# A two-block transformer kernel: one product for index key and weights, residual in the accumulators, unread products in TensorE's waits

## The diff under test

- Index key and index weights become one product with 40 rows. ScalarE copies rows 32 to 39 to `wiT`; after the projection `qc0`, TensorE transposes them to tokens in a new job `wi`, and ScalarE drains that.
- In layer 1's experts, banks 0 to 3 are set by a product of the identity with `xres` instead of zeros, and VectorE multiplies each down product with the gate row while draining it to `ye` (ScalarE did that drain). At the end ScalarE squares the banks straight from the accumulators, and VectorE makes the output from them.
- In both layers, the clearing of banks 1 and 2 moves behind the ranking products.
- Products that nobody reads (`unread`) are put in front of some of TensorE's waits.
- In layer 0's mixer the first output product of the second token tile is cut in two, three convolution taps move behind the first result, and ScalarE's early `Sqrt` moves ahead of its wait.

```diff
+UNREAD_TURNS = {(0, 1): 6, (2, 0): 10, (2, 1): 4}
...
+            def unread(dst, n):
+                for _ in range(n):
+                    pe.matmul(dst.rearrange("p (a n) -> p a n", n=P), ones[:, :], spread(ident[:, :], 1, dst.shape[1] // P), start=True, stop=True,
+                              skip_group_check=True)
             def norm2(nth):
                 for t in range(TT):
+                    if (nth, t) in UNREAD_TURNS:
+                        unread(B(4)[:, t * P:t * P + P], UNREAD_TURNS[nth, t])
...
             over_channels("ln_mu", "u_ready", abx[3])
-            out_part(0, AB_OUT, 6, landed2, mixT, ROW1[:1])
+            out_part(0, AB_OUT, 6, landed2, mixT, ROW1[:1], 0, 2)
             over_channels("ln_var", "uq_ready", abx[4])
+            out_part(0, AB_OUT, 6, landed2, mixT, ROW1[:1], 2, 4)
             out_part(0, AB_OUT, 6, landed2, mixT, ROW1[1:])
+            unread(B(OWN_BANK["ln_mu"]), 2)
...
                 def clear(banks):
                     for b in banks:
-                        pe.matmul(B(b), zeros, xres[:, 0, 0:512], start=True, stop=True, skip_group_check=True)
-                pe.wait_ge(m["zero_ready"], i + 1)
+                        c = 512 * (b % 2)
+                        pe.matmul(B(b), ident[:, :] if i == 1 else zeros, xres[:, b // 2, c:c + 512], start=True, stop=True, skip_group_check=True)
+                if i == 0:
+                    pe.wait_ge(m["zero_ready"], 1)
                 clear((3,))
                 pe.wait_ge(m["exp_in"], 2 * i + 1)
-                clear((0, 1, 2))
+                clear((0,))
                 pe.wait_ge(m["sel_ready"], i + 1)
...
                 pe.matmul(B(5)[:, NE:2 * NE], earlier[:, :], sel_e[:, 1, :], start=False, stop=True).then_inc(m["rank_ps"], 1)
+                clear((1, 2))
...
             for k in range(DT):
-                pe.matmul(b[0:32, 0:S], w[:, k, 256:288], hT[:, k, :], start=(k == 0), stop=(k == DT - 1))
-            for t in range(TT):
-                for k in range(DT):
-                    last = pe.matmul(b[:, S + 8 * t:S + 8 * t + 8], hT[:, k, t * P:t * P + P], w[:, k, 288:296], start=(k == 0), stop=(k == DT - 1))
+                last = pe.matmul(b[0:40, 0:S], w[:, k, 256:296], hT[:, k, :], start=(k == 0), stop=(k == DT - 1))
             filled2(last)
+            def index_weights():
+                drained2("ki")
+                b = job2("wi")
+                for t in range(TT):
+                    last = pe.transpose(b[:, 8 * t:8 * t + 8], wiT[0:8, t * P:t * P + P], ident[0:8, 0:8])
+                filled2(last)
...
             mixed(2)
+            drained2("gate1b")
+            unread(B(OWN_BANK["gate1a"]), 2)
             mixed(3)
...
+            act.activation(orec[:, 0:1], lnsq, ACT.Sqrt)
             act.wait_ge(s2["job_filled"], JOB2["ln_mu"] + 1)
             stand(act, s2["job_drained"])
-            act.activation(orec[:, 0:1], lnsq, ACT.Sqrt)
...
-                        down(pr, 0)
-                        down(pr, 1)
+                        if i == 0:
+                            down(pr, 0)
+                            down(pr, 1)
...
+                if i == 1:
+                    for t in range(TT):
+                        k = NORM_STAT[4] + t
+                        act.wait_ge(m["last_scatter"], 4 * (before + n) + 2 * t + 1)
+                        act.activation(region(1024 * t, 1024), bank[:, 2 * t:2 * t + 2, :].rearrange("p b n -> p (b n)"), ACT.Square,
+                                       accum_out=stat[:, k % len(STATS), 0:1]).then_inc(s2["stat_ready"], 1)
...
-            conv_b(high, 16, 25)
+            conv_b(high, 16, 22)
             drained("ab9")
             dve.tensor_tensor(mixT[:, 0:4, :], abx[1][:, :, :], abx[0][:, :, :], ALU.mult).then_inc(s2["y_ready"], 1)
-            conv_b(high, 25, 30)
+            conv_b(high, 22, 30)
...
+                def gated_outputs(pr):
+                    if i == 1:
+                        for hf in range(2):
+                            c = slice(512 * hf, 512 * hf + 512)
+                            dve.wait_ge(m["y_filled"], 2 * pr + hf + 3)
+                            dve.tensor_tensor(ye[:, c], (G, U)[hf], gbc2[:, c], ALU.mult).then_inc(m["y_drained"], 1)
...
+                if i == 1:
+                    dve.wait_ge(s2["final_in"], 16)
+                    for t in range(TT):
+                        k = n_stat[0]
+                        n_stat[0] += 1
+                        dve.wait_ge(s2["rstd_ready"], k + 1)
+                        dve.scalar_tensor_tensor(out_sb[:, t, :], both(t), rstd[:, k % len(STATS), 0:1], fin_g, ALU.mult, ALU.mult).then_inc(s2["o_ready"], 1)
+                    return n
```

More of the change, by code:

```diff
@@ L80 @@
 JOBS2 = (["ab%d" % i for i in range(10)] + ["gate0a", "gate0b"]
-         + ["ln_mu", "ln_var", "qi", "ki", "qc0", "rel0", "rel1", "qc1", "rel2", "rel3", "kc0", "rel4", "rel5", "kc1", "rel6", "rel7", "vc0", "vc1"]
+         + ["ln_mu", "ln_var", "qi", "ki", "qc0", "wi", "rel0", "rel1", "qc1", "rel2", "rel3", "kc0", "rel4", "rel5", "kc1", "rel6", "rel7", "vc0", "vc1"]
          + ["qd0", "qd1", "kd0", "oc0", "kd1", "vd0", "oc1", "vd1", "cm0", "cm1", "od00", "od01", "gate1a", "gate1b", "cm2", "cm3"])
@@ L406, in first_and_second_block @@
         wix = region(7424, 16).rearrange("p (t h) -> p t h", t=TT)
+        wiT = region(6656, 256)
         top8 = region(7440, 16).rearrange("p (t n) -> p t n", t=TT)
@@ L791, in _ @@
                     first_tables2()
-                if n in (NORM_STAT[1] + 1, NORM_STAT[3] + 1):
+                if n == NORM_STAT[1] + 1:
                     own.do(pool.memset(zeros, 0.0))
@@ L1467, in _ @@
                 projection(nm, unit)
+                if nm == "qc0":
+                    index_weights()
                 if heads:
@@ L1811, in _ @@
                 act.activation(kiT[32 * r:32 * r + 32, :], b[0:32, 0:S], ACT.Copy)
-            out2(act.activation(wix[:, :, :], b[:, S:S + 16].rearrange("p (t h) -> p t h", t=TT), ACT.Copy))
+            out2(act.activation(wiT[0:8, :], b[32:40, 0:S], ACT.Copy))
             def relevance(h):
@@ L1851, in _ @@
                 projected(nm)
+                if nm == "qc0":
+                    b = j2("wi")
+                    out2(act.activation(wix[:, :, :], b[:, 0:16].rearrange("p (t h) -> p t h", t=TT), ACT.Copy))
                 for h in heads:
@@ L1885, in _ @@
             moe(1, n0)
-            first_squares(1)
         @block.vector
@@ L2678, in moe @@
                 n = dve.value_load(passes_i[i][0:1, 0:1], min_val=1, max_val=4)
+                if i == 1:
+                    dve.wait_ge(s2["gate_row_drained"], 2)
                 def masked_in(h0, h1):
@@ L2725, in quad @@
                         dve.sem_inc(m["p_ready"], 1)
+                    gated_outputs(2 * it)
                     chunks[3]()
@@ L2730, in quad @@
                     chunks[5]()
+                    gated_outputs(2 * it + 1)
                     mo.wait()
@@ L2768, in moe @@
                     dve.sem_inc(m["p_ready"], 1)
+                if i == 1:
+                    dve.wait_ge(s2["final_in"], 16)
[5 more added lines that the diff above has]
+                    return n
                 dve.wait_ge(s2["gate_row_drained"], i + 1)
                 updated(2 * i + 2, lambda t, hf: dve.wait_ge(m["last_scatter"], 4 * (before + n) + 2 * t + hf), scratch,
-                        scaled_second if i == 0 else finished, None, True)
+                        scaled_second, None, True)
                 return n
[L2774 to L2778, removed]
             n0 = moe(0, True, 0)
```

## The program it belongs to

```
# layer 0 mixer: two convolutions, then one output projection
y_a = gate_b * conv3(gate_c * x_a)
y_b = silu(layernorm(conv31(val_b * sigmoid(glu_gate)) + bias))
x = x + g1 * (concat([y_a, y_b]) @ w_out)

# layer 1 mixer: the index scores that choose 64 keys of each query
q_c, k_c, v_c, q_idx, k_idx, w_idx, q_d, k_d, v_d = split_cols(h @ w_in, sizes)
#   q_idx: 8 heads x 32;  k_idx: 32 columns;  w_idx: 8 columns
rel   = einsum('bqhd,bsd->bqhs', q_idx, k_idx)
score = einsum('bqhs,bqh->bqs', relu(rel), w_idx) * scale_idx

# both layers: 32 experts, the best 2 of each token
h = modulate(rmsnorm(x, norm_g), sh2, sc2)
x = x + g2 * hier_moe(h, ...)      # (silu(xb @ w_gate[e]) * (xb @ w_up[e])) @ w_down[e], times the token's gate
# after layer 1
return rmsnorm(x, final_norm_g)
```

## Baseline

| what | before |
|---|---|
| median of 3 runs | 2002.57 us (2001.15 to 2003.13) |
| the profiled execution: its own time, its span | 2000.23 us, 1998.5 us |
| TensorE products busy | 1945.2 us (97%) |
| VectorE, ScalarE, GpSimd busy | 1027.9, 369.7, 122.8 us |
| mean granted TensorE clock | 0.99 of full |
| HBM read over the span | 296 GB/s |
| HBM read in the expert loop, 1600 to 1960 us | 427 GB/s |
| chain that ended last: TensorE, VectorE | 86%, 8% |

### One profiled run, no edit

The page is one execution under the profiler, slowest core; times in us unless marked ns, Lnnn a source line. Parts: engine busy times, 40 slices in busy tenths (PEclk is TensorE's granted clock), DMA queues, the critical chain, the costliest instruction groups (busy, mean ns, idle before and its releaser), DMA issues.

```text
span 1998.5 us, 21703 instructions
## 1 busy us (share of the span) xinstructions
PE 1945.2 (97%) x8110; PEld 1074.1 (54%) x8110; DVE 1027.9 (51%) x1945; ACT 369.7 (18%) x775; POOL 122.8 (6%) x217
## 2 busy tenths in 40 slices
PE   8999999999999999899999999989999999999997
PEld 5557666545676658554444344447765444344442
DVE  3456875445586759776678686752544011011102
ACT  2421001033100010131111111111332211111111
POOL 1122210011121100000000000000000000000000
PEclk9999999999999999989999999999999999999999
DMA  7437876334587851659999999993254999999995
GB/s 264 156 127 256 297 290 256 141 126 169 180 291 287 304 211 43 256 231 410 426 428 428 425 427 427 427 352 127 85 205 193 407 428 427 426 428 426 426 427 233
DMA packets 113351, 593.14 MB, mean 297 GB/s; under 512 B 17767, under 2 KB 22374, under 8 KB 85990
## 3 DMA queue, kind: packets, MB, share of 16 engines
q1 hardware_dynamic: 99430, 541.48, 67.5%
q0 software_dynamic: 13824, 50.34, 7.1%
HBM read 590.74 MB, written 1.05 MB: 296 GB/s over the span
## 4 chain that ended last, share of the span: by engine, by line
PE 86%; DVE 8%; issue 2%; DMA 1%; POOL 1%; ACT 1%; DVEq 0%; SPq 0%; POOLq 0%; ACTq 0%
PE bank L1251 28%; PE bank L897 11%; PE bank L910 10%; PE bank L1124 6%; PE bank L829 6%; PE bank L1226 5%; PE bank L1242 4%; DVE work L2692 3%; PE bank L1034 3%; PE bank L1144 2%; PE bank L943 1%; PE bank L1398 1%; DMA ring<-in_moe_w_up 1%; PE bank L1234 1%; POOL rstd L749 1%
## 5 line engine op out<-in xcount | busy, mean ns | idle before, releaser
L1251 PE MATMUL bank<-ring,work 128*64 128x512 f32 x2240 | 632.7, 593 | 1.5 <-DMA ring<-in_moe_w_up 1.4
L1251 PEld LDWEIGHTS bank<-ring,work 128*64 128x64 f32 x2240 | 202.1, 137 | 311.5 <-issue 311.3
L2692 DVE SCALAR_TENSOR_TENSOR work<-work 128x512 f32<-128x512 f32 x384 | 262.0, 746 | 6.7 <-DVE work L2690 5.3
L897 PE MATMUL bank<-hT,ring 128*128 128x256 f32 x1024 | 225.1, 379 | 0.7 <-ACT hT L1555 0.7
L897 PEld LDWEIGHTS bank<-hT,ring 128*128 128x128 f32 x1024 | 194.4, 190 | 36.9 <-issue 11.7
L2702 DVE SCALAR_TENSOR_TENSOR work<-work,bank 128x512 f32<-128x512 f32 x32 | 21.9, 686 | 353.7 <-ACT work L1760 353.7
L1251 PE MATMUL bank<-seventh,work 128*64 128x512 f32 x384 | 169.1, 593 | 0.0
L1251 PE MATMUL bank<-work 128*64 128x512 f32 x312 | 140.3, 594 | 0.0
L1124 PE MATMUL bank<-hT,ring 128*128 128x256 f32 x608 | 138.3, 389 | 0.4 <-ACT hT L1670 0.4
L829 PE MATMUL bank<-ring,hT 128*128 128x512 f32 (+1 forms) x320 | 135.0, 579 | 0.0
L1124 PEld LDWEIGHTS bank<-hT,ring 128*128 128x128 f32 x608 | 118.1, 196 | 19.8 <-issue 3.2
(11 more groups left out here) (410 smaller groups left out, 2068.8 us busy)
## 6 DMA issues: line engine op xcount, KB each, us to landing
ring<-in_moe_w_gate SPq DMA_DIRECT2D x51, 2048.0 KB, 16.5
ring<-in_moe_w_down SPq DMA_DIRECT2D x44, 2048.0 KB, 19.6
ring<-in_moe_w_up SPq DMA_DIRECT2D x43, 2048.0 KB, 18.6
ring<-in_w_down SPq DMA_DIRECT2D x16, 2048.0 KB, 11.8
ring<-in_w_up SPq DMA_DIRECT2D x16, 2048.0 KB, 11.6
xn<-in_ada_w POOLq DMA_DIRECT2D x48, 512.0 KB, 6.4
work<-in_ada_w POOLq DMA_DIRECT2D x48, 512.0 KB, 7.4
ring<-in_w_in SPq DMA_DIRECT2D x10, 2048.0 KB, 8.0
```

The source lines that it names most:

```text
L897: last = pe.matmul(b[:, (c % 2) * S:(c % 2) * S + S], w[:, k, c * P:c * P + P], hT[:, k, :], start=(k == 0), stop=(k == DT - 1))
L1251: last = pe.matmul(b[h, :], x[:, k, h], rows_of(i, j + e, k)[:, c0:c0 + 512], start=(k == 0), stop=(k == kk - 1))
L2692: mo.do(dve.scalar_tensor_tensor(fl(bias[:, h]), mask_b, rbt[:, bass.ds(12 * bk + h, 1)], fl(bias[:, h]), ALU.mult, ALU.add))
```

## On the chip

The edit saved 1.2% of the run time.

| | before | after |
|---|---|---|
| median of 4 runs | 2002.59 us (2001.15 to 2003.13) | 1978.6 us (1977.19 to 1979.08) |
| ratio, 95% interval | | 0.988, 0.9863 to 0.9897 |
| profiled execution: time, span | 2000.23, 1998.5 us | 1978.87, 1977.1 us |
| VectorE, ScalarE busy | 1027.9, 369.7 us | 1043.4, 351.9 us |

The kernel is 24.0 us faster by the medians, 21.4 us by the two traces. Routing products score the experts for each token; the gather collects the tokens of a quad of experts.

The account below looks back on a forecast made before the run. Where the change acts in the second stage, TensorE was taken to bound the kernel. Terms 5.0 + 1.5 + 2.5 + 3.2 + 1 + 1 = 14.2 us, cut to 12.5 off 2002.6, gave 1990 us, range 1985 to 1996.

Parts of the forecast that it names:

- coverage of low-clock stretches: Low clock priced at layer 1's query projection (1.6 us) and first projection (about 1.5 of its excess of 1.7).
- Expert loops as the place where nothing happens: Both expert loops pull weights at 427 GB/s; no weight moves, only output copies change engine, so the gain must come outside.
- The feared way to slower: Expert loop: VectorE drains down products late, hidden products wait; 1 us at each of 16 pairs, 2006 us; slower 0.03.
- Index products: Layer 1: 3.67 us of records go, 0.3 us transpose comes, low-clock stretch at query projection goes: 3.4 + 1.6 us.
- Fills ahead of layer 1's first projection: Ten and four unread products ahead of the 8.82 us projection win back about 1.5 us of its excess of 1.7.
- Two clearing products off the path: Routing, both layers: two of four clearing products leave the path, half of 3.44 us each; 2.5 us for both.
- Convolution stage: Three taps moved shorten a 2.64 us wait by perhaps 2; two unread products may give 1 back: 1 us.
- The last output projection: Unread products ahead of the last output projection gain 1 us.
- Tail: After the last scatter: square at most 1.3, GpSimd's root 1.9, multiply 1.28 end near 1992.3 instead of 1995.45: 3.2 us.
- The discount of 1.7 us for gains stuck in waits behind: Some of the 14.2 us sticks in later waits (top-k before first softmax, a fill too long), so 12.5 is taken.

## Afterwards

### Why the direction was right and the size too small

The kernel went from 2002.59 to 1978.6 us, 24.0 us faster; 12.6 were forecast. The main cause is TensorE's clock. In the traces the touched stretches are 22.7 us shorter, and about 11.6 of these are products that ran at TensorE's upper clock where they had run at the lower one: 4.8 between layer 0's routing products (they score the experts) and its first expert product, 3.3 in two projections of layer 1, 1.7 in its last output projection, 0.6 up to its first expert product and 1.2 in layer 0's first projections. Of the rest, 4.3 are the tail, 3.5 the 8-column products that are gone, 2.7 an earlier and less interrupted output projection in layer 0's mixer, and some 0.7 is spread in small pieces. The clock's part is not luck of the two executions traced: the mean granted clock was 0.989 to 0.991 in all fifteen executions of the kernel before and 0.997 to 0.999 in all four of the kernel after.

The step that failed is the prediction's coverage of low-clock stretches. It priced them where it had looked, in layer 1, and put nothing for layer 0's routing, gate row, clearing and gather, where 4.8 us lay. Below, each step in turn; a fill is a group of unread products put ahead of a wait.

**Expert loops as the place where nothing happens: right.** They took 454.8 and 450.9 us before and after. The feared way to slower, VectorE draining the down products late, did not occur; with the drains, the gate row and the residual put back where they had been the second loop took the same 450.9 us.

**Index products, 5.0 us forecast: right in both terms.** The stretch is 5.10 us shorter. With key and weights apart again it was 5.09 us longer, and the query projection behind the 8-column products took 8.70 us again instead of 7.11. In all six traces without these products it took 7.10 or 7.11, in both traces with them 8.70.

**Fills ahead of layer 1's first projection, 1.5 us forecast: 2.0 measured.** Without any unread product that stretch was 1.72 us longer, the projection back at 8.53 us; it took 8.52 to 8.82 us in the three traces without this fill and 7.14 or 7.15 in the five with it. The fill ahead of layer 0's first projections, for which I had put nothing, was worth 1.2 us in the same comparison (72.27 us instead of 73.46 up to the first output product); with the convolution stage in its old order half of that is lost in the wait behind (75.01 us, and 75.59 in the kernel before). All unread products together were worth 1.4 us by the medians, with overlapping intervals.

**Two clearing products off the path, 2.5 us forecast: wrong in its mechanism.** They ran while VectorE was still selecting experts. In layer 0, both at full clock, the gather started 12.43 us after the start of the routing products in a kernel with the old order (the kernel before with only the 40-row product and the residual in the accumulators) and 12.45 us in the kernel after. I read them as the last thing waited for because the chain of waits named them; with 5.30 us of TensorE's work beside 5.27 us of VectorE's, moving one saves nothing. At the lower clock it can be otherwise: in layer 0 of the kernel before, gate row and clearing took 8.1 us. No run moves the clearing back alone to price that.

**Convolution stage, 1 us forecast: the mis-sized term.** Up to the second half of the output projection the gain is 3.9 us. Three taps moved behind the first result gave 2.74 us where I had put 2 (with the stage's old order put back, that much more wait stood ahead of the first output product). Cutting one output product in two, for which I had put nothing, gave 1.7. The fill overran its wait by 1.2 us, as I had feared at 1; without that fill alone the kernel took 1976.19 us, 2.4 less than with it, with overlapping intervals. The old order as a whole cost 6.2 us by the medians, more than the 5.0 us that its trace shows for this stage and the routing.

**Layer 0's routing, not forecast: 4.8 us, the step that failed.** The prediction read the low clock in layer 1 only. Between the routing products and the first expert product, layer 0 had run at granted clocks of 0.78 to 0.87 and now ran at 1.00. This was the largest omission. It is not the work of one part. In the trace without unread products the stretch stayed at full clock, in that with the old convolution order too. And in two runs whose program up to there is that of the kernel after, the routing products lost 2 us to the lower clock (5.68 and 5.70 us where 3.72 stands). With the 40-row product and the residual alone, the gather took 5.46 us, as in the kernel before, while the routing ran at full clock. So where a low stretch falls varies from one execution to the next. That the kernel before has more of them in all is shown by its mean granted clock; which share of these 4.8 us is the change's and which that of the two executions traced, and what in the program sets the clock here, stays open. The last output projection, 1.0 us forecast for its fill and 1.70 gained, is alike, and its gain is luck as far as the fill goes: it ran at full clock with the fill and without it, and was slow in the kernel before alone.

The Trainium skill, in "TensorE: Matmul & The Clock Gate", section "What's actually happening", says that the activity window behind the clock is free-running, so that the point of a change varies with where the work falls in it. The traces agree: after TensorE had been idle for 3.3, 3.9 and 3.3 us ahead of the first output product, that product took 7.10 us (kernel before), 8.50 us (old convolution order) and 8.52 us (40-row product and residual alone).

**Tail, 3.2 us forecast: 4.3 measured.** With the old tail put back alone, the time rose by 4.3 us. The missing 1.1 us is GpSimd. I took its root at the 1.9 us of the old tail, but 1.1 of that was GpSimd held for the whole of VectorE's multiply: 1.28 us for a one-column operation that took 0.19 once the multiply read from the accumulators. The Trainium skill, in "SBUF — State Buffer", section "SBUF: two separate sides", says that a VectorE operation with both inputs in SBUF, once it has started, shuts out a GpSimd operation that reads SBUF for the whole instruction. The traces agree: before, the two ended at 1993.44 and 1993.50 us.

**The discount of 1.7 us for gains stuck in waits behind: wrong.** Attention behind the index products took 132.14 and 132.10 us, so what was saved ahead arrived in full; the one fill longer than its wait was already in the convolution term.

So the sum failed at its coverage. Its named terms came to 14.2 us and brought 17.0, with the clearing's 2.5 wrong and the others too small; 4.8 more lay in a stretch it had not read; and the discount took 1.7 off.

### What to carry to other kernels

Read the granted clock of every stretch with waits, not only of the one that the change names, and put each product of known form beside its duration at full clock. A wait that is removed, or a set of very narrow products, can be worth half as much again as its own length by what runs behind it (2.74 and 1.39 us, 3.5 and 1.6 us here); but where a low stretch falls is partly chance, so compare the mean granted clock of many executions before pricing one from a single profile. Size an unread fill by the wait that is left after the other edits, and take it out if the next product ran at full clock without it: here two of four places paid (1.7 and 1.2 us), one did nothing and one cost 1.2 us. Before taking a product off a chain of waits, compare its end with the end of the other engine's work that runs beside it.

### What the hardware showed beyond expectation

- Sixteen 8-column products (3.67 us, TensorE's records back to back) were followed by 8.70 us for a projection that takes 7.10, in both traces that have them and none of the others.
- With an identical program up to that point, the routing products took 3.72, 5.68 and 5.70 us in three traces, and TensorE had not been idle for longer than 0.7 us at a time in the 30 us before the slow ones. Yet the mean granted clock of the kernel before stayed at 0.989 to 0.991 in fifteen executions.
- A product of 40 rows takes 3.58 us for sixteen records, one of 32 rows 3.57.
- A VectorE multiply that reads an accumulator bank takes the 1.28 us of the one that reads its input from SBUF, and leaves GpSimd free (0.19 against 1.28 us for a one-column operation).
